# Five nested loops of two turns for each width class of experts on TensorE

### Which function is being tuned?

```python
def expert_block(args):
    tok, g, e = args
    u = h_pad[tok] @ w1[e] + b1[e]
    glu = jnp.minimum(u[:, :D_FF], SWIGLU_LIMIT)
    lin = jnp.clip(u[:, D_FF:], -SWIGLU_LIMIT, SWIGLU_LIMIT)
    act = glu * jax.nn.sigmoid(SWIGLU_ALPHA * glu) * (lin + 1.0)
    y = act @ w2[e] + b2[e]
    return y * g[:, None].astype(y.dtype)
```

### Which lines change?

The two loops (4 over 8) of each class become five nested loops of two turns each, with the comparison in front of the contents of every level. The body of a turn is the same and stands once in each class, as before.

```diff
+            def one(w, N):
+                n = pe.snap(at, min_val=1, max_val=N_EXP - 1)
+
+                def read_next():
+                    pe.reg_load(following, T["turns"][0:1, 0, bass.ds(n + 1, 1)])
+                wide(n, N, read_next)
+                pe.reg_mov(width, following)
+                pe.reg_add(at, at, 1)
+
+            def doubled(w, N, level):
+
+                if level == 0:
+                    one(w, N)
+                    return
+                with pe.Fori(0, 2):
+                    with pe.If_eq(width, w):
+                        doubled(w, N, level - 1)
+                    pe.nop()
+
             for w, N in enumerate(WIDTHS):
-                with pe.Fori(0, 4):
-                    with pe.If_eq(width, w):
-                        with pe.Fori(0, N_EXP // 4):
-                            with pe.If_eq(width, w):
-                                n = pe.snap(at, min_val=1, max_val=N_EXP - 1)
-
-                                def read_next():
-                                    pe.reg_load(following, T["turns"][0:1, 0, bass.ds(n + 1, 1)])
-                                wide(n, N, read_next)
-                                pe.reg_mov(width, following)
-                                pe.reg_add(at, at, 1)
-                            pe.nop()
-                    pe.nop()
+                doubled(w, N, N_EXP.bit_length() - 1)
```

### What does the profiler show before the change?

How to read it: one execution, slowest core, us unless ns; L and a number is a source line. 1 busy time by engine, 2 the same in 40 slices (tenths; PEclk the granted TensorE clock), 3 DMA queues, 4 the chain that set the end, 5 groups by cost and what they waited for, 6 DMA issues and landing times. The chain is left out here.

```text
span 3149.6 us, 66420 instructions
## 1 busy us (share of the span) xinstructions
PE 2813.5 (89%) x26577; PEld 2306.5 (73%) x26578; DVE 1498.5 (48%) x4074; ACT 672.4 (21%) x1457; POOL 297.9 (9%) x473
## 2 busy tenths in 40 slices
PE   6977999888888888895899998999999999999995
PEld 4545545347474747455899998989999999999984
DVE  3424777145757565244455554444444444434321
ACT  2213665122222222121111111111111011101100
POOL 0000000001010101112101110110101101001001
PEclk9987999999998989896999999999999999999997
DMA  5000000100000000715999998998999898878631
GB/s 180 0 3 13 1 1 1 33 21 3 21 3 21 12 11 3 279 54 163 298 337 343 339 337 273 323 289 287 301 292 310 270 294 272 288 245 263 211 107 33
DMA packets 390153, 514.58 MB, mean 163 GB/s; under 512 B 20680, under 2 KB 300904, under 8 KB 389992
## 3 DMA queue, kind: packets, MB, share of 16 engines
q1 hardware_dynamic: 368984, 440.39, 42.3%
q0 software_dynamic: 19568, 67.15, 8.4%
q10 hardware_dynamic: 1440, 4.74, 0.4%
HBM read 471.57 MB, written 40.67 MB: 163 GB/s over the span
## 5 line engine op out<-in xcount | busy, mean ns | idle before, releaser
L531 PE MATMUL x_PU<-x_hT,w 128*64 128x112 f32 (+6 forms) x10496 | 985.9, 279 | 49.5 <-issue 48.4
L531 PEld LDWEIGHTS x_PU<-x_hT,w 128*128 128x128 f32 (+1 forms) x10496 | 971.7, 169 | 64.6 <-issue 55.7
L579 PE MATMUL x_PY<-x_act_T,x_w 128*64 128x112 f32 (+7 forms) x4816 | 508.3, 279 | 0.0
L579 PEld LDWEIGHTS x_PY<-x_act_T,x_w 128*128 128x128 f32 (+1 forms) x4816 | 489.4, 175 | 7.5 <-issue 3.0
L663 ACT ACTIVATE x_sig<-x_glu 128x256 f32<-128x256 f32 x256 | 106.7, 417 | 1314.8 <-DVE x_glu L691 1314.8
L691 DVE TENSOR_SCALAR x_glu<-x_PU,x_bias 128x256 f32<-128x256 f32 x256 | 123.9, 484 | 496.5 <-PE x_PU L531 496.5
L708 DVE TENSOR_SCALAR x_yT<-x_PY,x_bias 128x256 f32<-128x256 f32 x256 | 112.1, 480 | 366.0 <-PE x_PY L579 366.0
L762 POOL DMA_INDIRECT out_rows<-x_ysb,x_idx_out x59 | 95.3, 1615 | 1346.9 <-DVE x_ysb L720 1123.7
L1810 PE MATMUL f_PX<-xnT,f_W 128*128 128x512 f32 x384 | 169.1, 599 | 7.1 <-DMA f_W<-in_w_in 7.0
L1810 PEld LDWEIGHTS f_PX<-xnT,f_W 128*128 128x128 f32 x384 | 73.5, 193 | 99.8 <-issue 93.3
L958 PE MATMUL p_PP<-w_nsa,xnT 128*128 128x512 f32 (+1 forms) x384 | 141.7, 529 | 3.0 <-ACT gates L999 1.5
(11 more groups left out here) (833 smaller groups left out, 3624.2 us busy)
## 6 DMA issues: line engine op xcount, KB each, us to landing
w<-in_moe_w SPq DMA_DIRECT2D x256, 1024.0 KB, 8.5
x_w<-in_moe_w SPq DMA_DIRECT2D x64, 2048.0 KB, 7.8
f_W<-in_w_in SPq DMA_DIRECT2D x12, 512.0 KB
w_nsa<-in_w_in SPq DMA_DIRECT2D x8, 652.0 KB, 14.1
yT<-in_x SPq DMA_DIRECT2D x8, 512.0 KB, 6.5
yT<-in_nsa_cmp_w SPq DMA_DIRECT2D x2, 2048.0 KB, 12.2
wout<-in_w_out SPq DMA_DIRECT2D x8, 512.0 KB, 13.3
x<-in_x ACTq DMA_DIRECT2D x8, 512.0 KB
```

The costliest lines, as they stand in the source:

```text
L531: last = nc.tensor.matmul(PU[rows, c % 4, side, 0:N], w1[c // 2][:, k, side, cols], hT[:, k, 0:N], start=(k == 0), stop=(k == DC - 1))
L579: last = nc.tensor.matmul(PY[rows, pair % 2, c % 2, 0:N], w2[c // 4][:, k, cols], act_T[:, k, 0:N], start=(k == 0), stop=(k == FC - 1))
```

### How fast was the old version?

| what | value |
|---|---|
| median of 3 runs (lowest, highest) | 3148.46 us (3148.11, 3157.32) |
| the profiled execution's own time | 3151.38 us |
| its span | 3149.6 us |
| TensorE matmul busy, weight load busy | 2813.5 us (89%), 2306.5 us (73%) |
| VectorE, ScalarE, GpSimd busy | 1498.5, 672.4, 297.9 us |
| idle of TensorE in front of L531, put down to "issue" | 48.4 us in 31 times |
| turns of TensorE after expert 0 in the classes 112 to 256 | 9, 4, 8, 5, 3, 1, 1 |
| idle in front of the first turn of class 112 | 7.51 us |
| the same for the six classes behind it, added up | 31.99 us |
| first `up` of class 112, and each later one | 26.90 us, 24.75 us |

### What happened to the run time?

The edit hardly moved the run time (+0.21%).

The changed kernel takes 3156.76 us (median of 20 runs, 3151.79 to 3162.05), the kernel before 3150.79 us (median of 20 runs, 3144.83 to 3157.32). The ratio is 1.0021, with a 95% interval of 1.0014 to 1.0028: slower by 6.6 us, between 4.4 and 8.8 us. The prediction was 3142 us, in a range of 3133 to 3151. It counted from 3148.46 us, the median of three runs of the kernel before; with 20 runs that median is 2.3 us higher.

The account below looks back on a forecast made before the run. The prediction took TensorE, waiting between experts only for its sequencer, to set the pace of the experts' stretch. Its terms, -14.1+6.2+2-2, gave some -8 us; it took -6.5 us: 3142 us, range 3133 to 3151.

Parts of the forecast that it names:

- Control flow on TensorE is on the path: Experts' stretch: between two experts TensorE waits for no data, only for its own sequencer.
- Empty turns, -14.1 us for 21 of them: Six changes of class: empty turns go from 43 to 22, at about 0.67 us each, worth 14.1 us.
- Crossings inside a class: Between turns of one class: loop ends go from 1 to 16, at 0.41 us each, adding 6.2 us.
- Three more levels at each change of class, +2 us in all: Changes of class: three more loop levels entered and left, some 0.1 us a level, adding 2 us in all.
- The clock, 2 us given back: TensorE after changes of class: shorter idle times keep the granted clock higher, giving back about 2 us, less losses elsewhere.
- the deep crossings: Turns inside a class where several loop levels end together: expected to lose some clock; no separate size given.
- The strongest way to a slower kernel: Loop control between experts costs more: 3153 us, up to 3160 if the clock falls too; chance of over 0.3% slower 0.08.
- levels entered and left at the price of a crossing: Changes of class, in the slower case: every added level costs 0.41 us, 3 times 7, 9 us.
- crossings at the price of an empty turn: Inside a class, in the slower case: each added loop end costs 0.67 us, 15 times, 10 us.

### Why was the prediction wrong?

The changed kernel is slower mainly because each of the five nested levels costs TensorE's sequencer about 0.47 us whenever it is left and entered, at every change of class as well as inside a class; the 18 levels added at the six later changes of class (ahead of the first turns of the classes 128 to 256) alone cost 8.5 us. The prediction had that price nearly right inside a class (0.41 us) and put it at 0.1 us between classes. The numbers below are idle times of TensorE between two experts, as means of two profiles for the kernel before and the changed kernel, and from one profile for each other kernel.

- **Control flow on TensorE is on the path: right.** With only the four turns of the kernel before's outer loop cut to two, the time fell by 11.5 us (ratio 0.9959, 0.9945 to 0.9972) and the idle time at the changes of class by 7.8 us. No other engine took the time back.
- **Empty turns, -14.1 us for 21 of them: right.** Twelve empty turns less measured 7.79 us, 0.65 us each, so 21 are 13.7 us.
- **Crossings inside a class (a level left and entered again between two turns), +6.2 us: right.** The idle time ahead of the 24 turns inside a class went from 8.9 to 15.5 us, by 6.6 us for 15 more crossings, 0.44 us each.
- **Three more levels at each change of class, +2 us in all: this step failed.** It read a line through three changes of class, 0.55 us + 0.67 us for each empty turn, and took the 0.55 us for an ordinary turn's idle time with almost nothing left for two levels. But an ordinary turn, at 0.23 us (the row below, from the kernel before) to 0.49 us, holds one jump back to the head of the loop and one comparison itself, and a change of class holds those only in its empty turns. Less one such pass, put at the 0.65 us of an empty turn, an ordinary turn is worth -0.42 to -0.16 us: the sequencer begins with it while TensorE still works. The 0.55 us less that leaves 0.71 to 0.97 us for two levels, as an estimate 0.36 to 0.49 us each, from the same trace.

```profile
2205.90 29.92 PE L531 MATMUL x_PU<-x_hT,w 128*128 128x136 f32 x256 [0.23 <-issue]
```

The runs bear it out. Three loops of one turn put around the kernel before, with as many empty turns and crossings as it had, made the six changes 9.9 us longer (0.55 us a level, with bounds in a register) and the kernel 9.6 us slower between the medians (ratio 1.0028, 1.0015 to 1.0041). With one of the five levels taken out of the changed kernel the changes shrank by 6.7 us, of which 3.9 us are six empty turns and 2.8 us six levels at 0.46 us. In the changed kernel itself the six changes shrank by 5.2 us where the empty turns alone would have given 13.7 us; the 8.5 us between are the 18 added levels, 0.47 us each. The first entry into class 112 adds another 0.6 us, with 3 levels entered only.

The trace has the instructions of TensorE's sequencer too (PEldq), so the price can be read without a difference of kernels. These are the lines of the loops between the last turn of class 112 and the first of class 128: count, shortest, median and longest in ns, first and last start. The first six are the kernel before (L637 and L639 are its outer and inner loop, L638 and L640 their comparisons, L641 begins the next turn), the last five the changed kernel (L650 is every loop, L651 every comparison, L637 begins the next turn).

```profile
L637 PEldq COMPARE_BRANCH  x3: 76/207/208, 1908.3 to 1909.6; - x3
L638 PEldq COMPARE_BRANCH  x3: 75/207/207, 1908.6 to 1909.8; - x3
L639 PEldq ALU_OP  x8: 32/36/36, 1903.6 to 1908.0; - x8
L639 PEldq COMPARE_BRANCH  x8: 76/207/209, 1903.6 to 1908.1; - x8
L640 PEldq COMPARE_BRANCH  x8: 63/207/207, 1903.9 to 1910.1; - x8
L641 PEldq FUSED_REGOPS  x1: 41/41/41, 1910.2 to 1910.2; - x1
...
L650 PEldq ALU_OP  x9: 32/36/36, 1916.8 to 1920.3; - x9
L650 PEldq COMPARE_BRANCH  x9: 76/76/209, 1916.9 to 1920.3; - x9
L650 PEldq MOVE  x5: 29/29/29, 1920.5 to 1921.4; - x5
L651 PEldq COMPARE_BRANCH  x9: 63/75/208, 1917.1 to 1921.5; - x9
L637 PEldq FUSED_REGOPS  x1: 41/41/41, 1921.6 to 1921.6; - x1
```

In the kernel before, seven empty turns of the inner loop fill the 4.4 us between the first and the last ALU_OP of L639: 0.63 us each. In the changed kernel the 4.8 us from 1916.8 to 1921.6 us hold four empty turns, 2.5 us, and five levels, each left once and entered once: 2.3 us, 0.46 us a level.

- **The clock, 2 us given back: wrong in sign.** The first `up` of the six later classes did get shorter, by 3.2 us together, but that the shorter idle times did it isn't shown: with the three loops put around the kernel before, these idle times were longer and the same `up` products shorter too, by 2.6 us. And two or three turns of the changed kernel behind a crossing ran partly at 1.2 GHz (granted clock 0.66 over 5 us after 0.90 us of idle), 1.65 us longer each, 4.1 us as the mean of two profiles; two profiles of the kernel before have no such turn inside a class. With 0.7 us at the first entry, and less 0.2 us at expert 0, which the change doesn't touch, it makes +1.4 us. The prediction had allowed for the deep crossings to lose something; in these two profiles it was crossings of one level and one of two, and never that of three.

So the sum of the measured terms is -13.7 + 6.6 + 8.5 + 0.6 + 1.4 = +3.4 us, against some -8 us in the sum of the prediction. The experts' stretch grew by 3.1 us between the means of two profiles each (1642.8 to 1645.9 us), which agrees. Of the 6.6 us of the measured ratio (4.4 to 8.8), some 3.5 us aren't in that stretch. In the profiles the stages ahead of the experts took 1474.4 and 1476.4 us in the changed kernel, and 1469.5 and 1472.5 us in the kernel before, with unchanged code. With one level fewer they took 1469.9 us. The two profiles of the same kernel before already differ by 3.0 us there, so chance is large enough for much of it, but two profiles of each don't show that it was chance; this part stays open.

The strongest way to a slower kernel that the prediction named was the right one in its second half: levels entered and left at the price of a crossing (3 times 7, 9 us). Its first half, crossings at the price of an empty turn, didn't come.

The Trainium skill, "Advanced Engine Details and Errata", section "Control Flow Timing", puts a compare-and-branch at about 108 ns. The trace differs, and it decides here: the COMPARE_BRANCH rows above take some 207 to 209 ns where they jump, as in an empty turn, and 63 to 76 ns where they don't, as in a level that is left or entered.

### What carries over to other kernels?

Count control flow by what the sequencer really passes: here an empty turn was worth 0.65 us and a level left and entered 0.47 us. So a deeper nest pays only where the empty turns that it removes are more than about 0.7 of the times that an added level is left and entered, those inside a class included, on the counts that the data really have; here it was 21 empty turns against 15 crossings, 18 levels at changes of class and the first entry. When a constant is read from a line through several waits, ask what an ordinary wait holds that the others hold only in their slope. And a loop's overhead on TensorE isn't only its idle time: with three more levels in every turn, 50 us of idle cost 78 us of time.

### What did the runs show of the hardware that was not expected?

- Short idle times can bring the clock down, and not always. With three more levels in every turn TensorE was idle for about 1.9 to 2.1 us ahead of 23 of the 24 turns inside a class; in 14 of them the `up` products were 1.3 to 3.0 us longer, with a granted clock of 0.66 and 0.69 over 5 us in two of them, and in 10 they weren't. In the changed kernel it happened after 0.90 us of idle, and not after 1.81 us; with one level fewer it happened after 1.38 and 1.79 us, and not after 0.90 us. In four profiles of kernels without more crossings inside a class (the kernel before twice, with three loops put around it, with its outer loop cut to two), none of the 96 turns inside a class had a longer `up`. The Trainium skill, "TensorE: Matmul & The Clock Gate", says in its Part 1 on the clock gate that the same kernel shows different numbers of slow matmuls at its start from run to run. The two profiles of the changed kernel show the same between the experts: three such turns in one, two in the other.
- In the change of class behind class 112, a comparison with a branch took 207 to 209 ns where it jumped and 63 to 76 ns where it didn't, so most of an empty turn's 0.63 us is its two jumps.
- In the features stage, far ahead of any change, the products took 169 us in some profiles and 172 to 173 us in others, of the same code, 172.3 and 169.1 us in two profiles of the same kernel.
